# Opening the first projections by pairs of contraction tiles instead of unit by unit

**Profile.** One profiled execution on the slowest core, in us unless ns is written; L12 is line 12 of the kernel. 1 busy time (PEld: TensorE's weight loads), 2 busy tenths in 40 slices (PEclk: granted clock), 3 DMA queues, 4 the chain that ended last, 5 costly groups with the idle time before them and its releaser, 6 DMA issues.

```text
span 1627.7 us, 20128 instructions
## 1 busy us (share of the span) xinstructions
PE 1590.7 (98%) x8043; PEld 1264.7 (78%) x8043; DVE 853.2 (52%) x1206; ACT 607.9 (37%) x972; POOL 648.0 (40%) x289
## 2 busy tenths in 40 slices
PE   7999999999999999999999998999999999999997
PEld 6876766788886877778887786787888888888886
DVE  4547586675133543333445756376687873443424
ACT  6624435564333533222322343454233332222222
POOL 3432223355731433434443345233244344444441
PEclk9999999999999999999999999999999999999999
DMA  6432211243530377763333334221143233333331
GB/s 215 117 91 65 63 55 53 85 123 108 182 112 26 99 252 261 259 204 93 104 97 109 89 89 131 65 65 53 52 157 102 78 104 91 103 92 103 92 102 53
DMA packets 272176, 178.83 MB, mean 110 GB/s; under 512 B 8385, under 2 KB 250275, under 8 KB 271828
## 3 DMA queue, kind: packets, MB, share of 16 engines
q1 hardware_dynamic: 267692, 168.14, 34.3%
q10 hardware_dynamic: 3832, 7.29, 1.2%
q0 software_dynamic: 560, 2.12, 0.4%
HBM read 171.73 MB, written 5.79 MB: 109 GB/s over the span
## 4 chain that ended last, share of the span: by engine, by line
PE 91%; DVE 4%; ACT 2%; issue 1%; DMA 1%; SPq 0%; ACTq 0%; DVEq 0%
PE ps L1159 56%; PE ps L1171 12%; PE ps L1185 5%; PE ps L1303 3%; PE ps L1308 2%; PE ps L1317 1%; PE ps L1530 1%; PE ps L1474 1%; PE ps L1249 1%; DVE cL L2314 1%; PE ps L1455 1%; PE ps L1367 1%; PE ps L1341 1%; PE ps L1353 1%; PE ps L1390 1%
## 5 line engine op out<-in xcount | busy, mean ns | idle before, releaser
L604 POOL TENSOR_TENSOR WL<-raw,WH 128x1024 fp32r<-128x1024 f32 (+2 forms) x272 | 631.7, 2325 | 942.5 <-ACT WH L640 942.1
L640 ACT ACTIVATE WH<-raw 128x1024 fp32r<-128x1024 f32 (+2 forms) x272 | 276.0, 1015 | 767.7 <-PE ps L1159 579.9
L1159 PE MATMUL ps<-hH,WH 128*128 128x512 f32 x704 | 178.8, 396 | 7.4 <-DVE cL L2314 4.6
L1159 PE MATMUL ps<-hL,WH 128*128 128x512 f32 x704 | 174.9, 391 | 0.0
L1159 PE MATMUL ps<-hH,WL 128*128 128x512 f32 x704 | 173.8, 389 | 0.0
L1159 PEld LDWEIGHTS ps<-hH,WH 128*128 128x128 f32 x704 | 132.1, 190 | 40.8 <-issue 9.0
L1159 PEld LDWEIGHTS ps<-hL,WH 128*128 128x128 f32 x704 | 132.9, 189 | 28.2
L1159 PEld LDWEIGHTS ps<-hH,WL 128*128 128x128 f32 x704 | 132.1, 188 | 27.5
L1171 PE MATMUL ps<-hH,WH 128*128 128x512 f32 x328 | 136.9, 417 | 0.1
L1171 PE MATMUL ps<-hH,WL 128*128 128x512 f32 x328 | 128.7, 392 | 0.0
L1171 PE MATMUL ps<-hL,WH 128*128 128x512 f32 x328 | 128.2, 391 | 0.0
(11 more groups left out here) (520 smaller groups left out, 2638.4 us busy)
## 6 DMA issues: line engine op xcount, KB each, us to landing
raw<-in_w_in_dram SPq DMA_DIRECT2D x64, 512.0 KB, 3.7
raw<-in_w_mlp_dram SPq DMA_DIRECT2D x64, 512.0 KB, 3.8
ada_w<-in_w_ada_dram SPq DMA_DIRECT2D x48, 512.0 KB, 5.0
raw<-in_w_gate_up_dram SPq DMA_DIRECT2D x44, 512.0 KB, 5.7
raw<-in_w_out_dram SPq DMA_DIRECT2D x16, 512.0 KB, 3.7
raw<-in_w_ckv_dram SPq DMA_DIRECT2D x16, 512.0 KB, 3.9
raw<-in_w_down_dram SPq DMA_DIRECT2D x16, 448.0 KB, 3.5
raw<-in_w_cq_dram SPq DMA_DIRECT2D x8, 512.0 KB, 4.6
```

Source lines behind the costliest of these rows:

```text
L604: pool.tensor_tensor(WL[un.slot][:, 0:s_.kt, 0:n], raw[un.slot][:, 0:s_.kt, 0:n], WH[un.slot][:, 0:s_.kt, 0:n].bitcast(F32), ALU.subtract) ...
L640: act.activation(WH[un.slot][:, 0:s_.kt, 0:n], raw[un.slot][:, 0:s_.kt, 0:n], ACT.Copy).then_inc(high_done, 1)
L1159: ins = pe.matmul(dst, w[un.slot][:, q, 0:m], a[:, q, :], start=(k == 0), stop=(k == 3 * kt - 1))
```

**Old kernel.**

- median of 3 runs: 1629.48 us (1629.09 to 1629.55)
- profiled execution: 1629.46 us
- its span, first to last instruction: 1627.7 us
- mean granted TensorE clock: 0.994
- TensorE busy: 1590.7 us, 98%
- VectorE, ScalarE, GpSimd busy: 52%, 37%, 40%

**Reference program.**

```python
h = rmsnorm(x, norm_mix_g)              # x: 512 tokens x 1024
z = h @ w_in                            # 1024 x 5120
qa, ka = z[..., OFF_QA:OFF_KA], z[..., OFF_KA:OFF_VA]   # 512 columns each
va = ...                                # 512 columns, then qb, kb, vb, ga, gb
qa = apply_rope(qa, cos, sin); ka = apply_rope(ka, cos, sin)
ya = diff_attention(qa, ka, va, ...)
```

**Modification.** The stage `rope` (8 units of the column form) becomes two: `ra`, four wide units that cover its first 512 columns (the four tiles of `qa`), and `rb`, four column units for `ka`. The tokens are loaded in four quarters of 256 columns (two contraction tiles), and a slab of `ra` is issued behind each of the first three quarters; the tables follow the fourth. TensorE waits for a quarter in front of each pair of token tiles. Its opening then works on four banks at once: for each pair of tiles c the 16 high products (`start_high`), with the tiles 4 to 7 between them, and a pair later the 8 low products (`start_low`). The wait for the root (`stat_r`) comes behind `start_low(1)`, `start_low(2)` behind the statistic transposes, and the last pair is done bank by bank, 24 matmuls behind one wait for its low part. ScalarE's order changes: the high parts of slabs 0 to 2 come behind tiles 0, 3 and 5, all eight squares behind tile 7, and the high part of the fourth slab between the second and the third square. The rotary step of the four `ra` units is released unit by unit through `v_done`. The transposed tiles use the banks 3, 4, 6 and 7, as bank 5 now gathers. Where `v_done` is counted later, the counts rise by 3.

The core of the diff (left out: the semaphores' declarations and the raised counts):

```diff
-            Stage("rope", 8, DT, columns(w_in), (0, 1, 2, 5, 6)),
+            Stage("ra", 4, DT, row_pairs(w_in, 0), (0, 1, 2, 5), True),
+            Stage("rb", 4, DT, columns(w_in, c0=4), (6, 0, 1, 2)),
...
-            for e in range(2):
-                some = slice(e * D // 2, (e + 1) * D // 2)
-                sp.dma_start(tok[:, :, some], t["x"][0].rearrange("(t p) d -> p t d", p=P)[:, :, some]).then_inc((tok_in, tok2_in)[e], 16)
...
-            load(0, SLOTS)
+            for e in range(DT // 2):
+                some = slice(2 * e * P, (2 * e + 2) * P)
+                sp.dma_start(tok[:, :, some], t["x"][0].rearrange("(t p) d -> p t d", p=P)[:, :, some]).then_inc(tok_q[e], 16)
+                if e < SLOTS:
+                    load(e, e + 1)
...
-                if k in (1, 2, 4):
-                    high((1, 2, 4).index(k))
-                if k in (3, 5, 6, 7):
-                    tok_square(0, (3, 5, 6, 7).index(k))
-            for tt in range(ST):
-                tok_square(1, tt)
+                if k in (0, 3, 5):
+                    high((0, 3, 5).index(k))
+            for e in range(2):
+                for tt in range(ST):
+                    if (e, tt) == (0, 2):
+                        high(SLOTS)
+                    tok_square(e, tt)
...
+            high(at["ra", 1].u + SLOTS)
+            for k in range(8):
+                if k >= 2:
+                    high(rope_units[k].u + SLOTS)
+                swapped(k)
...
+                if k % 2 == 0:
+                    pe.wait_ge(tok_q[k // 2], 16)
...
+            def start_high(c, k):
+                wh = wide(WH[rope_units[c].slot])
+                for a in (hH, hL):
+                    for j in range(4):
+                        pe.matmul(bank(rope_units[j].bank), wh[:, k, j * P:(j + 1) * P], a[:, 2 * c + k, :],
+                                  start=(c == 0 and k == 0 and a is hH), stop=False)
...
-            for c in range(DT + 2):
-                if c < DT:
-                    pe.wait_ge(h_ok, c + 1)
-                    start_high(0, c)
-                    start_high(1, c)
-                if c >= 2:
-                    start_high(2, c - 2)
-                if c < 4:
-                    token_tile(4 + c)
-            start_low(0)
-
+            for c in range(3):
+                pe.wait_ge(high_done, c + 1)
+                for k in (0, 1):
+                    pe.wait_ge(h_ok, 2 * c + k + 1)
+                    start_high(c, k)
+                    if c < 2:
+                        token_tile(4 + 2 * c + k)
+                if c:
+                    start_low(c - 1)
             pe.wait_ge(stat_r, 1)
+            pe.wait_ge(h_ok, DT)
             for tt in range(ST):
                 ins = pe.transpose(ps[:, 7, tt * P:(tt + 1) * P], tok_r[:, tt:tt + 1].to_broadcast([P, P]), ident[:])
             ins.then_inc(stat_sum, 1)
-            start_low(1)
             start_low(2)
+            pe.wait_ge(low_done, rope_units[3].u + 1)
+            wh, wl = wide(WH[rope_units[3].slot]), wide(WL[rope_units[3].slot])
+            for j in range(4):
+                for w, a in ((wh, hH), (wh, hL), (wl, hH)):
+                    for k in (0, 1):
+                        ins = pe.matmul(bank(rope_units[j].bank), w[:, k, j * P:(j + 1) * P], a[:, 6 + k, :],
+                                        start=False, stop=(w is wl and k == 1))
+                ins.then_inc(v_done if j < 3 else unit_done, 1)
             pe.wait_ge(const_in, 1)
-            units("rope", hH, hL, S, 3, 5)
+            unit(at["rb", 0], hH, hL)
...
-            units("rope", hH, hL, S, 5)
+            units("rb", hH, hL, S, 1)
...
-                if k == 5:
+                if k == 4:
                     dve.wait_ge(vec_t, 2)
```

More of the change, by code:

```diff
@@ L385, in build @@
                 in_bank[one.bank] = outs
+        rope_units = [at[name, i] for name in ("ra", "rb") for i in range(4)]
+        OPEN_BANK = (3, 4, 6, 7)
         def first_u(name):
@@ L410, in build @@
                ("up", "out", "co", "gu", "dn2", "wo", "m1", "m2_3")}
-        tok2_in = sem("tok2_in")
+        tok_q = [sem(f"tok_in{i}") for i in range(DT // 2)]
         table_ok = sem("table_ok")
@@ L701, in _ @@
                 act.wait_ge(x_t, k + 1)
-                act.activation(hH[:, k, :], bank(3 + k % 4), ACT.Identity, scale=vcol("norm_mix_g", k)).then_inc(mix_high, 1)
-                if k in (1, 2, 4):
-                    high((1, 2, 4).index(k))
-                if k in (3, 5, 6, 7):
-                    tok_square(0, (3, 5, 6, 7).index(k))
-            for tt in range(ST):
-                tok_square(1, tt)
+                act.activation(hH[:, k, :], bank(OPEN_BANK[k % 4]), ACT.Identity, scale=vcol("norm_mix_g", k)).then_inc(mix_high, 1)
+                if k in (0, 3, 5):
[5 more added lines that the diff above has]
+                    tok_square(e, tt)
             root_table()
@@ L713, in _, with swapped @@
             act.activation(r[:], bank(7), ACT.Copy).then_inc(r_ok, 1)
[L715 to L719, removed]
+            def swapped(k):
+                un = rope_units[k]
+                if k < 3:
+                    act.wait_ge(v_done, k + 1)
+                else:
+                    act.wait_ge(unit_done, un.u + 1)
+                if k >= 2:
+                    act.wait_ge(roped, k - 1)
                 for b in range(4):
-                    ins = act.activation(tmp[un.i % 2][32 * (b ^ 1):32 * (b ^ 1) + 32, :],
+                    ins = act.activation(tmp[k % 2][32 * (b ^ 1):32 * (b ^ 1) + 32, :],
                                          ps[32 * b:32 * b + 32, un.bank, :], ACT.Copy)
                 ins.then_inc(rot_done, 1)
-            follow("rope", swapped)
+            high(at["ra", 1].u + SLOTS)
+            for k in range(8):
+                if k >= 2:
+                    high(rope_units[k].u + SLOTS)
+                swapped(k)
             act.wait_ge(table_ok, VEC_OK)
@@ L1240, in token_tile, with start_low @@
                 for i in range(ST):
-                    ins = pe.transpose(ps[:, 3 + k % 4, i * P:(i + 1) * P], tok[:, i, k * P:(k + 1) * P], ident[:])
+                    ins = pe.transpose(ps[:, OPEN_BANK[k % 4], i * P:(i + 1) * P], tok[:, i, k * P:(k + 1) * P], ident[:])
                 ins.then_inc(x_t, 1)
[L1244 to L1255, removed]
+            def start_high(c, k):
[4 more added lines that the diff above has]
+                                  start=(c == 0 and k == 0 and a is hH), stop=False)
+            def start_low(c):
+                wl = wide(WL[rope_units[c].slot])
+                pe.wait_ge(low_done, rope_units[c].u + 1)
+                for k in (0, 1):
+                    for j in range(4):
+                        ins = pe.matmul(bank(rope_units[j].bank), wl[:, k, j * P:(j + 1) * P], hH[:, 2 * c + k, :],
+                                        start=False, stop=False)
                 ins.then_inc(unit_done, 1)
-            pe.wait_ge(tok_in, 48)
+            pe.wait_ge(tok_in, 32)
             pe.transpose(ps[:, 2, 0:DT], gain_rows[:], ident[0:DT, 0:DT]).then_inc(vec_t, 1)
@@ L1261, in _ @@
                 token_tile(k)
-            pe.wait_ge(tok2_in, 16)
-            for c in range(DT + 2):
-                if c < DT:
-                    pe.wait_ge(h_ok, c + 1)
-                    start_high(0, c)
-                    start_high(1, c)
-                if c >= 2:
-                    start_high(2, c - 2)
-                if c < 4:
-                    token_tile(4 + c)
-            start_low(0)
+            for c in range(3):
[7 more added lines that the diff above has]
+                    start_low(c - 1)
             pe.wait_ge(stat_r, 1)
+            pe.wait_ge(h_ok, DT)
             for tt in range(ST):
@@ L1904, in _ @@
                 dve.wait_ge(mix_high, k + 1)
-                low(bank(3 + k % 4), vcol("norm_mix_g", k), hH[:, k, :], hL[:, k, :]).then_inc(h_ok, 1)
-                dve.tensor_copy(x[:, k, :], bank(3 + k % 4)).then_inc(x_c, 1)
+                low(bank(OPEN_BANK[k % 4]), vcol("norm_mix_g", k), hH[:, k, :], hL[:, k, :]).then_inc(h_ok, 1)
+                dve.tensor_copy(x[:, k, :], bank(OPEN_BANK[k % 4])).then_inc(x_c, 1)
             dve.wait_ge(x_sq, 2 * ST)
@@ L1922, in _ @@
             for k in range(8):
-                un = at["rope", k]
-                dve.wait_ge(unit_done, un.u + 1)
+                un = rope_units[k]
+                if k < 3:
+                    dve.wait_ge(v_done, k + 1)
+                else:
+                    dve.wait_ge(unit_done, un.u + 1)
                 dve.wait_ge(rot_done, k + 1)
@@ L1966, in values @@
                         ins.then_inc(bank_free, 1)
-            values("va", 0, [(vA[:, tt, :], None, tok_r[:, tt:tt + 1], True) for tt in range(ST)])
-            values("vb", 3, [(vB[:, tt, :], None, tok_r[:, tt:tt + 1], True) for tt in range(ST)])
```

(8 more changed lines are left out.)

**Forecast.** TensorE, busy 98% of the span, was taken as the bound. A last-pair start later by 0.15 us plus 1.1 for the clock gave +1.3 on 1629.48: 1630.8 us, range 1627.0 to 1634.2.

**Outcome.** Run time stayed within half a per cent, up by 0.2%.

The changed kernel takes 1631.32 us (median of 22 runs, 1629.94 to 1633.96) beside 1628.01 (22 runs, 1627.21 to 1629.8) for the kernel before: ratio 1.002, 95% interval [1.0013, 1.0026], so +3.3 us. The profiled execution took 1631.34 us, with a span of 1629.5.

What follows compares the result with a forecast made beforehand.

Steps and rivals of the forecast that it cites:

- Transfers: Opening loads in seven pieces: first token quarter usable at 5.2 to 5.6 us, second at 7.9 to 8.3, fourth at 13.8 to 14.1.
- Rival C: Opening loads: transfers don't overlap, each 512-KB piece takes its own 3.7 us, time 1638; chance 0.02.
- To the last tile: TensorE's opening up to its last token tile: ends at 19.9 us, bounds 18.5 and 20.7, with 1.4 lost to the clock.
- the 21 that the prediction names as a sign of being wrong: TensorE's opening: a last token tile later than 21 us would show the forecast wrong.
- ScalarE's chain: Behind the last token tile: squares end at 27.9 us, statistics come at 29.7, TensorE waits 2.5.
- GpSimd's chain: Fourth slab's low part queued behind the bias table's round trip: last pair's matmuls start at 35.2 us, against 35.05, +0.15.
- rival A: Last pair of the opening: fourth slab's low part comes in time, start at 31.95, clock holds, 1626.4 us; chance 0.12.
- The clock: Behind TensorE's two opening waits: clock most likely falls, costing between 0 and 3.0 us, taken as 1.1.
- rival B: Clock falls at the second wait's end, all 6.8 low us lie on matmuls: 3.4 lost, 1633.0 us; chance 0.16.
- What cost nothing: Bank rotation, column cuts, rotary copies, VectorE's operations, moved vector transposes and new counts: no added time.
- point 35.05: Moment in the kernel before from which TensorE has no pause; the change is worth what it moves this point.
- The clear loss: Whole kernel slower by more than about 0.2% (3.3 us), the part told from no change; chance 0.20.

Runs made afterwards that it cites:

- both edits: Changed kernel with GpSimd's bias-table round trip behind the fourth low part and four squares between the token tiles: 1625.45 us, 0.9983 of the kernel before.

**Why the prediction was right, and where its sizes were off.**

The forecast was 1630.8 in 1627.0 to 1634.2, and 1631.32 was measured. That they lie 0.5 us apart is in part luck. The forecast was +1.3 on 1629.48, the median of the first three runs; over 22 runs the kernel before stands at 1628.01, and the change is worth +3.3. A base 1.5 too high and a change 2.0 too small nearly cancelled. Step by step:

1. **Transfers.** The first quarter's transposes start at 5.23 (forecast 5.2 to 5.6), the second's at 8.18 (7.9 to 8.3). Rival C is out: in the first profile the pieces of 512 KB moved at 381 to 395 GB/s from 4 to 14, with the DMA engines busy throughout (share 1.05 or more). The page DMA: Bandwidth & Descriptors of the Trainium skill, section Measured, asks for 1 MiB per transfer, from figures of transfers that GpSimd issued; for these pieces, queued behind one another by SyncE, it is not borne out. But in the other profiles with this order the second quarter came at 8.6 to 9.6; the rate between 6 and 8 was 381 in the first profile and 319 to 324 where it came latest. One execution's curve was too little to fix this term, and the forecast has no allowance for it.
2. **To the last tile.** 19.75 against 19.9; the clock rose at about 11.6 (10.9 to 14.1 was given), where the products' distance falls from 0.45 to 0.23. The matmuls had then run for 1.8 us and transposes before them since 8.18. Other executions: 19.7 to 21.6, past the bound of 20.7, and 21.13 in the second profile of the changed kernel, past the 21 that the prediction names as a sign of being wrong. In that profile the later quarter is 0.9 of the 1.4 us, a longer stretch at the lower clock the rest. The rise while transposes ran, which the prediction read at 9.3, is one execution's too: in the two later profiles of the kernel before all sixteen transposes lasted 421 ns or more, and the clock was up at the first product in the first (12.02) and only at about 18.6 in the second.
3. **ScalarE's chain.** Squares end at 27.60 (27.9), statistic transposes at 29.39 (29.7), the wait is 2.1 (2.5).
4. **GpSimd's chain.** It starts at 29.12 (29.4) and the block at 34.88 (35.2), behind a wait of 3.0 (3.3). The run with GpSimd's order changed shows that this wait is its order and nothing else; rival A, in which the low part would come in time, is what the opening becomes with that one edit, but its time is 1629.78 and not A's 1626.4.
5. **The clock.** It fell behind the second wait and not in the first, and cost 1.9 us (7.35 - 5.44) where I took 1.1. It was the same in all four profiles that have the second wait unfilled (7.35 or 7.36 each): the fall came 0.4 to 1.5 us into the block, and the 3.4 us at the lower clock ended inside it. So the place was that of rival B, with every low us on matmuls, but its 6.8 us did not come. In the earlier trace rows too the fall at 13.0 lies behind products that had begun again, at 12.35.
6. **What cost nothing** did cost nothing: from the block's end the rotary units run without a pause (42.23 to 64.24 in the chain), as before.

On the first two profiles the sum was +1.3 forecast and +1.9 measured: the clock's term came out 0.8 higher, with the wrong place of the fall, and the block started 0.3 earlier than forecast. The larger error seems to be in the base. The 3.0 us that I read as the kernel before's loss to the clock were those of one execution, the slowest of three: its point 35.05 is 34.35 on average. With the second quarter's landing on the other side (block at 34.88 and 36.23) the difference of the openings is 3.1, more than twice what I gave. By three profiles and two that is likely and not shown. The clear loss, to which I gave 0.20, is what came. The mechanism was right: the products' earlier start (9.80, against 12.35 in TensorE's timeline of the kernel before) was turned into two waits, first on ScalarE's squares, then on GpSimd's queue, and the clock took a further 1.9.

```profile
12.35 0.47 PE L1249 MATMUL ps<-hH,WH 128*128 128x512 f32 x1 [2.29 <-ACT WH L640]
```

Open: in six of the nine profiles of the changed and the edited kernels, and in none of the three of the kernel before, the clock falls once more for some 3.4 us between 960 and 976, far behind the change. The run with both edits has it (columns as in the earlier trace rows); in the first profiles of both kernels this stretch has 1.00:

```profile
960.00:970.00 10.00, 9.82 (x53) 8.46 (x53) 2.17 (x11) 4.99 (x8) 2.84 (x2) 0.83 0.38 106
```

At half speed that is about 1.7 us where it comes. The spans agree: the rest behind the start of the value units is 1566.3 to 1566.7 us in the six profiles that have it, and 1564.4 to 1565.3 in the six that don't, the three of the kernel before among them. It blurs the medians of runs that differ by as little, and in these profiles it takes back part of what a faster opening won. It may be part of the 3.3, and no run here tells what decides it.

**What to carry to other kernels.**

When work is moved ahead, ask of each operand of the moved block which engine's queue makes it and what stands in front of it there: here the low part hung on a round trip that hung on a norm's squares, and it had been free only because it was wanted late. Squares and tables that ran in another engine's idle time are not free at the end of the same chain. And take the cost of the lower clock from several executions before it goes into a sum: the end of the same opening differed by 1.5 us between runs of one program, 1.2 of it behind the first product.

**What the runs showed of the hardware.**

Filling a wait with matmuls that nobody reads kept the granted clock at 1.00 and made the next 24 real matmuls 1.6 us shorter. The granted clock did not fall in the second wait but 0.4 to 1.5 us after the matmuls had begun again, and stayed at 0.50 for 3.4 us, in all four profiles with that wait unfilled; behind the wait of 2.08 us alone it held. A float32 128x128 matmul showed as two records, 0.11 us apart. With the same queue of transfers the second 512 KB of tokens let TensorE go on between 8.2 and 9.6 us, from one execution to the next.
